# A new order of the mixer's instructions, and the widest pooling group summed by TensorE

**Trace summary.** The page is one execution under the profiler, slowest core; times in us unless marked ns, Lnnn a source line. Parts: engine busy times, 40 slices in busy tenths (PEclk is TensorE's granted clock), DMA queues, the critical chain, the costliest instruction groups (busy, mean ns, idle before and its releaser), DMA issues.

```text
span 871.8 us, 12972 instructions; the slowest of 8 cores (864.7 to 871.8 us)
## 1 busy us (share of the span) xinstructions
PE 743.6 (85%) x3800; PEld 346.3 (40%) x3800; DVE 535.2 (61%) x809; ACT 451.1 (52%) x860; POOL 266.9 (31%) x315
## 2 busy tenths in 40 slices
PE   0179596897678658599999999999999999999996
PEld 0034222343233334245545454454545444444442
DVE  0025383369597786668888888888888842232232
ACT  3026753667857657466666666666666631211111
POOL 2001281344543734124344434333343320000000
PEclk9989787898989969799999999999999999999999
DMA  9999939343665416852164261212120263224221
GB/s 185 169 168 213 206 67 184 59 161 108 151 205 121 113 71 175 168 146 50 24 122 80 47 117 27 47 26 49 26 49 2 49 181 121 97 97 144 97 97 72
DMA packets 58533, 93.52 MB, mean 107 GB/s; under 512 B 29632, under 2 KB 38220, under 8 KB 57440
## 3 DMA queue, kind: packets, MB, share of 16 engines
q0 software_dynamic: 10848, 35.52, 24.5%
q1 hardware_dynamic: 47064, 55.56, 21.6%
q10 hardware_dynamic: 552, 1.62, 0.6%
HBM read 101.87 MB, written 19.53 MB: 139 GB/s over the span
## 4 chain that ended last, share of the span: by engine, by line
PE 70%; DVE 8%; DMA 7%; issue 7%; ACT 6%; POOL 1%; DVEq 0%; another core or an unknown queue 0%; ACTq 0%; POOLq 0%; SPq 0%
PE ps L597 36%; PE ps L620 17%; DMA sb_stage<-w_ada 4%; PE ps L495 4%; PE ps L434 3%; PE ps L476 2%; DVE sb_rt L1216 2%; DMA modscr<-sb_SC 2%; PE ps L538 1%; PE ps L432 1%; DVE sb_thi L1194 1%; DMA sb_wu<-w_up 1%; PE ps L611 1%; DVE sb_thi L1176 1%; PE ps L558 1%
## 5 line engine op out<-in xcount | busy, mean ns | idle before, releaser
L597 PE MATMUL ps<-sb_h2raw,sb_wu 128*128 128x512 bf16 (+1 forms) x1760 | 335.5, 353 | 2.0 <-ACT sb_h2raw L745 1.7
L597 PEld LDWEIGHTS ps<-sb_h2raw,sb_wu 128*128 128x128 bf16 x1760 | 166.0, 97 | 171.0 <-issue 5.4
L1506 POOL TENSOR_TENSOR sb_fT<-sb_acc 128x510 bf16<-128x510 f32 (+1 forms) x110 | 122.4, 1113 | 221.0 <-ACT sb_acc L894 175.6
L1261 DVE SCALAR_TENSOR_TENSOR sb_acc<-ps,sb_vecs,sb_acc 128x510 f32<-128x510 f32 (+1 forms) x220 | 142.7, 667 | 52.7 <-ACT sb_acc L890 52.7
L890 ACT ACTIVATE sb_acc<-ps,sb_beff,sb_vecs 128x510 f32<-128x510 f32 x176 | 133.5, 777 | 72.4 <-PE ps L597 71.9
L1265 DVE SCALAR_TENSOR_TENSOR sb_acc<-ps,sb_vecs,sb_acc 128x510 f32<-128x510 f32 (+1 forms) x220 | 136.4, 662 | 0.1
L620 PE MATMUL ps<-sb_wdA,sb_fT 128*128 128x512 bf16 x576 | 126.9, 379 | 0.0
L1277 DVE SCALAR_TENSOR_TENSOR sb_rt<-ps,sb_stats,sb_G 128x1024 f32<-128x1024 f32 x16 | 20.5, 1284 | 110.6 <-ACT sb_stats L700 110.6
L620 PEld LDWEIGHTS ps<-sb_wdA,sb_fT 128*128 128x128 bf16 x576 | 56.4, 98 | 68.0
L558 PE MATMUL ps<-sb_w_out_sb,sb_mixT 128*128 128x512 bf16 x272 | 64.9, 397 | 18.5 <-DVE sb_rt L1216 17.2
L901 ACT ACTIVATE sb_rt<-ps 128x1024 f32<-128x1024 f32 x16 | 16.4, 1024 | 121.9 <-PE ps L620 121.9
(11 more groups left out here) (180 smaller groups left out, 787.8 us busy)
## 6 DMA issues: line engine op xcount, KB each, us to landing
sb_stage<-w_ada POOLq DMA_DIRECT2D x6, 2048.0 KB, 59.2
sb_wu<-w_up POOLq DMA_DIRECT2D x22, 512.0 KB, 5.1
sb_x1l<-x1scr SPq DMA_DIRECT2D x17, 512.0 KB, 4.0
yp<-sb_x1l SPq DMA_DIRECT2D x16, 512.0 KB, 2.9
sb_xn<-xp SPq DMA_DIRECT2D x11, 512.0 KB, 8.3
sb_wdA<-w_down POOLq DMA_DIRECT2D x3, 1536.0 KB, 14.7
sb_xr<-xp SPq DMA_DIRECT2D x8, 512.0 KB, 5.5
x1scr<-sb_xr SPq DMA_DIRECT2D x8, 512.0 KB, 4.5
```

Of the source, the lines that this page charges most:

```text
L597: ins = pe.matmul(ps[:, u_bank(n) + h, 0:N], lhsT=wu[:, j % 4, kk, h, :], rhs=h2T[:, kk, c0:c0 + N], start=(kk == 0), stop=(kk == 7))
L1261: c[h] = ch.inc(v.scalar_tensor_tensor(out=a, in0=u_ps(n, h, 1), scalar=v_ffn(h, j, 1), in1=a, op0=ALU.mult, op1=ALU.add))
L1506: g.tensor_tensor(out=fT[:, j, c0:c0 + N], in0=acc[:, n % 3, 0, 0:N], in1=acc[:, n % 3, 1, 0:N], op=ALU.mult).then_inc(g_f, 1)
```

**Timings so far.**

| | before |
|---|---|
| time, median of 3 runs | 875.12 us (874.96 to 876.63) |
| profiled execution, its own time | 873.38 us |
| span of its slowest core | 871.8 us (all cores 864.7 to 871.8) |
| busy TensorE, VectorE | 743.6 us, 535.2 us |
| busy ScalarE, GpSimd | 451.1 us, 266.9 us |
| TensorE busy in 210 to 260 us | 38.22 of 50 us |
| VectorE busy in 210 to 260 us | 39.06 of 50 us |
| TensorE busy in 410 to 800 us | 390 of 390 us |
| first long run of feed-forward matmuls on the chain | from 394.13 us |

**Computes.**

```python
def _multiscale_pool(u, buf, pos0):
    ...
    for g, w in enumerate(POOL_WINDOWS):          # (2, 4, 8, 16)
        ...
        cnt = jnp.minimum(pos + 1, w).astype(jnp.float32)[None, :, None]
        outs.append((end[..., sl] - start) / cnt)
    mean = jnp.concatenate(outs, axis=-1)
    return (mean - u.astype(jnp.float32)).astype(u.dtype), ext_raw[:, T:]

def _layer(...):
    h = _rms(x, g_pre1) * (1 + sc1) + sh1
    u = jnp.einsum('btd,de->bte', h, w_in)
    xb, gb, pb = u[..., :LRU_W], u[..., LRU_W:2 * LRU_W], u[..., 2 * LRU_W:]
    xc, new_conv = _causal_dwconv(xb, conv_buf, w_conv, b_conv)
    hr, h_last = _rglru(xc, h0, w_a, b_a, w_i, b_i, lam)
    lru_out = hr * jax.nn.gelu(gb)
    pz, new_pool = _multiscale_pool(pb, pool_buf, pos0)
    pz = jnp.einsum('btgi,gij->btgj', pz.reshape(B, T, POOL_GROUPS, POOL_GW), w_pool)
    ...
    m = jnp.einsum('bte,ed->btd', jnp.concatenate([lru_out, pz], axis=-1), w_out)
    x = x + ga1 * _rms(m, g_post1)
    h2 = _rms(x, g_pre2) * (1 + sc2) + sh2
    ...  # ConvFFN: up, causal conv, gelu gate, down, residual
```

**Patch.** The last pooling group takes the form of the other three: ScalarE copies its projection to a bf16 buffer with a halo of 15 rows, and TensorE sums 16 shifted views (and the row itself, negated) in PSUM; in the first tile a small matmul corrects the first 15 rows. GpSimd's adds and its `pzin` buffer go. On ScalarE the squares of the next tile's third and fourth row blocks stand earlier, and the reciprocal roots of both norms stand directly behind the first function of the second table; the first square of the output projection comes ahead of two decays. On VectorE a residual stands ahead of each pair of scans, and the first convolution of the next tile, with half of the products, ahead of scans 2 and 3. GpSimd casts that convolution after two of its four state copies.

```diff
@@ -143,12 +143,11 @@
...
         mixT = at("mixT", 108096, [128, 8, TM], BF16)
-        pzin = at("pzin", 116288, [128, TM], BF16)
-        ub = [at("ub0", 117312, [128, 1 + TM + 7], BF16), at("ub1", 118368, [128, 3 + TM + 5], BF16), at("ub2", 181920, [128, 7 + TM + 1], BF16)]
-        wps = at("wps", 119424, [128, 3, 128], BF16)
-        wpn = at("wpn", 139648, [128, 3, 128], BF16)
-        ramp = at("ramp", 182976, [128, 2, 8])
-        lead = at("lead", 183040, [128, 3, 8], BF16)
+        ub = [at("ub0", 117312, [128, 1 + TM + 7], BF16), at("ub1", 118368, [128, 3 + TM + 5], BF16), at("ub2", 181920, [128, 7 + TM + 1], BF16), at("ub3", 179808, [128, 15 + TM + 1], BF16)]
+        wps = at("wps", 116288, [128, 4, 128], BF16)
+        wpn = at("wpn", 139648, [128, 4, 128], BF16)
+        ramp = at("ramp", 182976, [128, 2, 16])
+        lead = at("lead", 183104, [128, 4, 16], BF16)
         gg = at("gg", 120384, [128, 4, TM])
@@ -513,22 +502,16 @@
...
                 need(v_wp, 1)
-                if g == 3:
-                    pe.wait_ge(g_pz, k + 1)
-                else:
-                    need(g_hp, 4 * k + g + 1)
-                    need(a_P, 4 * k + g + 1)
+                need(g_hp, 4 * k + g + 1)
+                need(a_P, 4 * k + g + 1)
                 if k == 0:
                     need(a_bc, 3)
-                    need(v_pz, min(g, 2) + 1)
+                    need(v_pz, g + 1)
                 if k < NPT:
...
                     need(a_P, 4 * NT)
-                if g == 3:
-                    pe.matmul(ps[:, z_bank(k, g), 0:N], lhsT=wpool_sb[:, g, :], rhs=pzin[:, 0:N], start=True, stop=True).then_inc(p_Z, 1)
-                    return
                 TS = seqs(k)[2]
@@ -756,30 +739,20 @@
...
                 need(v_init, 1)
-                if g < 3:
-                    w = 2 ** (g + 1)
-                    need(g_hp, 4 * k + g + 1)
-                    need(p_Z, 4 * (k - 1) + g + 1)
-                    if k < NPT:
-                        need(v_bin, 3)
-                        if k == NPT - 1:
-                            act.activation(out=stM[:, PP + g * 15:PP + g * 15 + 15], in_=ps[:, 2 + g, TM - 15:TM], func=AF.Identity, bias=bF[:, 8 + g, 0:1])
-                        act.activation(out=ub[g][:, w - 1:w - 1 + TM], in_=ps[:, 2 + g, :], func=AF.Identity, bias=bF[:, 8 + g, 0:1]).then_inc(a_P, 1)
-                        return
-                    act.wait_ge(v_sb, 8 + g + 1)
-                    need(g_tp, tails(NPT, g))
-                    new = stM[:, SP_ + g * 240: SP_ + (g + 1) * 240].rearrange("p (s r) -> p s r", r=15)[:, :, 7:15]
-                    act.copy(out=new, in_=v3(ps[:, 2 + g, 0:N], k))
-                    act.copy(out=ub3(k, g)[:, :, w - 1:w - 1 + TS], in_=v3(ps[:, 2 + g, 0:N], k)).then_inc(a_P, 1)
-                    return
-                need(g_pz, k)
-                need(g_tp, tails(k - 1, 3))
+                w = 2 ** (g + 1)
+                need(g_hp, 4 * k + g + 1)
+                need(p_Z, 4 * (k - 1) + g + 1)
                 if k < NPT:
                     need(v_bin, 3)
-                    act.activation(out=extp[:, 15:15 + TM], in_=ps[:, 2 + g, :], func=AF.Identity, bias=bF[:, 8 + g, 0:1]).then_inc(a_P, 1)
-                else:
-                    act.wait_ge(v_sb, 8 + g + 1)
-                    act.copy(out=pool3(k, g)[:, :, 15:15 + TS], in_=v3(ps[:, 2 + g, 0:N], k)).then_inc(a_P, 1)
+                    if k == NPT - 1:
+                        act.activation(out=stM[:, PP + g * 15:PP + g * 15 + 15], in_=ps[:, 2 + g, TM - 15:TM], func=AF.Identity, bias=bF[:, 8 + g, 0:1])
+                    act.activation(out=ub[g][:, w - 1:w - 1 + TM], in_=ps[:, 2 + g, :], func=AF.Identity, bias=bF[:, 8 + g, 0:1]).then_inc(a_P, 1)
+                    return
+                act.wait_ge(v_sb, 8 + g + 1)
+                need(g_tp, g + 1)
+                new = stM[:, SP_ + g * 240: SP_ + (g + 1) * 240].rearrange("p (s r) -> p s r", r=15)[:, :, 7:15]
+                act.copy(out=new, in_=v3(ps[:, 2 + g, 0:N], k))
+                act.copy(out=ub3(k, g)[:, :, w - 1:w - 1 + TS], in_=v3(ps[:, 2 + g, 0:N], k)).then_inc(a_P, 1)
 
@@ -958,7 +931,10 @@
                 tanh(k, 2)
                 if k >= 1:
                     evZ(k - 1, 2)
+                    sq1(k + 1, 2)
                 evP(k, 0)
+                if k >= 1:
+                    sq1(k + 1, 3)
                 evP(k, 1)
                 tanh(k, 3)
                 if k == 0:
@@ -984,34 +960,32 @@
                     evG(1, 0)
                     continue
                 evZ(k - 1, 3)
+                rstd1(k + 1, 2, 2)
+                if k >= 2:
+                    rstd2(k - 2, 2)
                 decay(k, 0)
                 decay(k, 1)
                 evP(k, 2)
                 evP(k, 3)
-                sq1(k + 1, 2)
-                sq1(k + 1, 3)
-                rstd1(k + 1, 2, 2)
-                if k >= 2:
-                    rstd2(k - 2, 2)
+                sqW(k - 1, 0)
+                rstdW(k - 1, 0, 1)
                 decay(k, 2)
                 decay(k, 3)
-                sqW(k - 1, 0)
-                rstdW(k - 1, 0, 1)
                 mult(k, 0)
                 sqW(k - 1, 1)
                 rstdW(k - 1, 1, 1)
                 mult(k, 1)
+                sq2(k - 1, 0)
                 sqW(k - 1, 2)
                 rstdW(k - 1, 2, 1)
                 evX(k + 1, 0)
-                sq2(k - 1, 0)
                 sq2(k - 1, 1)
                 rstd2(k - 1, 0)
-                sqW(k - 1, 3)
-                rstdW(k - 1, 3, 1)
                 sq1(k + 2, 0)
                 sq1(k + 2, 1)
                 rstd1(k + 2, 0, 2)
+                sqW(k - 1, 3)
+                rstdW(k - 1, 3, 1)
                 evG(k + 1, 0)
             sq2(NPT - 1, 2)
             sq2(NPT - 1, 3)
@@ -1123,10 +1097,10 @@
...
                 v.wait_ge(d_wpool, 16)
-                for g in range(3):
+                for g in range(4):
                     v.tensor_scalar(out=wps[:, g, :], in0=wpool_sb[:, g, :], scalar1=1.0 / 2 ** (g + 1), scalar2=None, op0=ALU.mult)
                 v.tensor_scalar(out=wpn[:, 0, :], in0=wpool_sb[:, 0, :], scalar1=-0.5, scalar2=None, op0=ALU.mult)
-                v.tensor_scalar(out=wpn[:, 1:3, :], in0=wpool_sb[:, 1:3, :], scalar1=-1.0, scalar2=None, op0=ALU.mult).then_inc(v_wp, 1)
+                v.tensor_scalar(out=wpn[:, 1:4, :], in0=wpool_sb[:, 1:4, :], scalar1=-1.0, scalar2=None, op0=ALU.mult).then_inc(v_wp, 1)
 
@@ -1327,6 +1301,7 @@
                     btA(k, q)
                 if k == 0:
                     pool_lead(2)
+                    pool_lead(3)
                     n1(1, 0)
                     n1(1, 1)
                 n1(k + 1, 2)
@@ -1340,19 +1315,21 @@
                 resid(k - 1, 0)
                 btB(k, 0)
                 btB(k, 1)
+                resid(k - 1, 1)
                 scan(k, 0)
                 scan(k, 1)
                 if k == 0:
                     ev_ada(2)
-                resid(k - 1, 1)
+                resid(k - 1, 2)
+                mix(k, 0)
+                mix(k, 1)
+                conv_of(k + 1, 0)
                 btB(k, 2)
                 btB(k, 3)
                 scan(k, 2)
                 scan(k, 3)
-                resid(k - 1, 2)
-                conv_of(k + 1, 0)
-                for q in range(4):
-                    mix(k, q)
+                mix(k, 2)
+                mix(k, 3)
                 resid(k - 1, 3)
             n2(NPT - 1, 0)
             n2(NPT - 1, 1)
@@ -1386,61 +1363,20 @@
...
                     src = stM[:, SP_ + c * 240: SP_ + (c + 1) * 240].rearrange("p (s r) -> p s r", r=15)
-                if c < 3:
-                    h = 2 ** (c + 1) - 1
-                    need(p_Z, 4 * (k - 1) + c + 1)
-                    if 0 < k < NPT:
-                        need(a_P, 4 * (k - 1) + c + 1)
-                        src = ub[c][:, TM:TM + h].unsqueeze(1)
-                    else:
-                        src = src[:, :, 15 - h:15]
-                    g.tensor_copy(out=ub3(k, c)[:, :, 0:h], in_=src).then_inc(g_hp, 1)
-                    return
-                need(g_pz, k)
-                need(g_tp, tails(k - 1, 3))
-                g.tensor_copy(out=pool3(k, c)[:, :, 0:15], in_=src).then_inc(g_hp, 1)
-
...
                 else:
...
+                    src = src[:, :, 15 - h:15]
+                g.tensor_copy(out=ub3(k, c)[:, :, 0:h], in_=src).then_inc(g_hp, 1)
+
+            def shift_p(c):
+
+                g.wait_ge(g_hp, 4 * NPT + c + 1)
+                rows = stM[:, SP_ + c * 240: SP_ + (c + 1) * 240].rearrange("p (s r) -> p s r", r=15)
+                g.tensor_copy(out=rows[:, :, 0:7], in_=rows[:, :, 8:15]).then_inc(g_tp, 1)
 
@@ -1545,23 +1481,22 @@
                 halo_p(k, 2)
                 halo_p(k, 3)
                 if k == NPT:
-                    tail_p(k, 0)
-                    tail_p(k, 1)
-                    tail_p(k, 2)
```

(36 more changed lines are left out.)

**Estimate beforehand.** The prediction took the mixer, where two engines alternate as the limit, to bound the kernel; 4.4 lost in iteration 1 less 2 x 4.6 won in iterations 2 and 3 gave -4.8 us, so 870.3 us, range 864 to 877.

**Outcome.** About level: a run takes 0.4% more time than it did.

| | before | after |
|---|---|---|
| time, median | 875.18 us (7 runs) | 878.85 us (7 runs) |
| ratio to before, 95% interval | | 1.004 (1.0028 to 1.0051) |
| profiled execution, its own time | 873.38 us | 878.61 us |
| span of its slowest core | 871.8 us | 877.1 us |

The forecast was 870.3 us (864 to 877), faster; the kernel became 3.7 us slower.

The account below looks back on a forecast made before the run.

Parts of the forecast that it names:

- 4.4 lost in iteration 1: Iteration 1: ScalarE's last pooling copy about 3 us later, decays behind the first square about 1.5: 4.4 us lost.
- 4.6 won in each of iterations 2 and 3: Iterations 2 and 3: earlier norms and unslowed VectorE work bring the next convolution 4.5 to 5 us sooner.
- about cancel: Last iteration: earlier norms and a residual ahead of the second pair of scans, before the weight loads, about cancel.
- the added matmuls at 3.4 us: TensorE's last pooling group grows from one matmul to 17, costing 3.7 us, about 3.4 more.
- the same shape as iteration 2: Iteration 3 was taken to have iteration 2's shape, and so the same gain of 4.5 to 5 us.
- 3.6 were forecast: Iteration 2: VectorE's first products start near 238.1 instead of 241.71, as the norms come 3 us sooner.
- 1.2 were forecast: Iteration 2: from the first products, about 21 us of unslowed VectorE work reach the next convolution near 259.5.
- the 3 us that were forecast for that copy: Iteration 1: ScalarE's last pooling copy waits for the longer matmul group and sits behind the norms, about 3 us.
- The rival named in the prediction: Added matmuls and ScalarE's order: iterations 2, 3 gain nothing, 1 and 4 lose about 3 each; chance of slower 0.15.

Follow-up runs that it names:

- the new order alone: Kernel before with only the new order of ScalarE, VectorE and GpSimd, widest group still summed by GpSimd: 875.1 us, ratio 1.0034; 874.8 over executions of like clock.
- the pooling alone: TensorE sums the widest group, all orders as in the kernel before: 875.53 us, ratio 1.0023; 874.6 over executions of like clock.

**Why the prediction was wrong.**

The prediction was a gain of 4.8 us: 4.4 lost in iteration 1, 4.6 won in each of iterations 2 and 3, nothing in the last. The measured stretches, cut at VectorE's last residual multiplication of each iteration, are 4.5 lost, 4.0 won, 1.1 won and 8.0 lost, with 1.5 us won back on the way into the feed-forward stage.

**The main cause is the last iteration**, where the sample tile is mixed. The step that failed was that earlier norms and a residual put ahead of the second scans "about cancel" there. From the last residual of iteration 3 to the sample tile's last scans the kernel took 31.8 us before and 39.8 after; with two edits in that iteration alone (three small state shifts on GpSimd ahead of the fourth halo copy, and VectorE's order of before) it took 32.9, and the median time, over executions of like clock, fell from 878.6 to 873.1 us (874.2 before the change). Two things add up to it:

- Up to the first residual, 28.2 us instead of 22.2. The prediction had the added matmuls at 3.4 us, but put nothing for them into the last iteration, and did not see what had been tied to them: the fourth group's halo on GpSimd now waits for TensorE to have read the old buffer, the state shifts wait behind it in the same list, and ScalarE's copies, tanh and table load wait for the shifts. With the three shifts ahead of that halo and every matmul in place it took 24.5. Of these 3.7 us 1.7 are TensorE's clock: 48 matmuls of the output projection took 12.30 us after 2.19 us of idle time and 10.62 after 0.28. The Trainium skill, "TensorE: Matmul & The Clock Gate", Part 1, "What's actually happening", gives 1.2 GHz for an idle and 2.4 GHz for a busy engine; the trace agrees, with a granted clock of 0.69 in the first 5.5 us of that projection and 1.00 before the change. With 15 of the 16 shifted matmuls left out there the stretch took 24.9 us, so their own time is on the path as well.
- From the first residual to the scans, 11.7 us instead of 9.5. With VectorE's order of before in that iteration it took 8.5. The prediction saw that the weight loads wait behind these scans, and set the earlier norms against the residual that now stands ahead of them. That residual and the two products behind it fill 3.0 us of VectorE there (350.98 to 353.98), but the first residual waits for the output projection, which came later and not earlier, so there was nothing to set against 3.2 us.

**Iteration 3 was said to have the same shape as iteration 2**, and has not. It prepares the sample tile, which has one block of rows, so the squares that the change moves ahead do not exist in it. Before, its first residual came 27.1 us after the iteration's convolution (264.27 to 291.37), against 32.7 in iteration 2 (205.78 to 238.52); after, both take about 30.8. Before, the convolution and first residual of iteration 2 and the first residual of iteration 3:

```profile
205.78 0.75 DVE L1147 SCALAR_TENSOR_TENSOR sb_xc<-sb_extc,sb_vecs,sb_xc 128x512 f32<-128x512 f32 x1
...
238.52 1.27 DVE L1216 SCALAR_TENSOR_TENSOR sb_rt<-ps,sb_stats,sb_G 128x1024 f32<-128x1024 f32 x1
...
291.37 1.27 DVE L1216 SCALAR_TENSOR_TENSOR sb_rt<-ps,sb_stats,sb_G 128x1024 f32<-128x1024 f32 x1
```

From the last residual of iteration 2 to the first of iteration 3 it took 29.7 us before, 29.6 with the new order alone and 33.5 with the pooling alone. So the earlier norms won nothing there, and the pooling cost 3.8 us. What was won behind it, 21.1 us from the first to the last residual instead of 25.5, paid for that: 55.2 us in all before and 54.2 after.

**Iteration 2 was near**: 4.6 forecast, 4.0 measured. The mechanism is the one stated, earlier norms and an undisturbed VectorE, but in other shares. VectorE's wait for the norms fell by 2.8 us, and without GpSimd's adds two products took 1.49 instead of 2.79 us. The products started 36.5 instead of 38.5 us after the last residual of iteration 1, 2.0 us sooner where 3.6 were forecast; from them to the next convolution it took 20.6 instead of 22.6 us, 2.0 less where 1.2 were forecast. The Trainium skill, "GPSIMD Engine Reference", section 1 "Specifications", says that GpSimd shares its SBUF interfaces with VectorE and that VectorE instructions with two SBUF inputs contend for them; the trace agrees, as the products have two and the residual multiplication, which reads PSUM and SBUF, took 1.27 us both beside the adds and after the change. Before, it is the row at 238.52 above, while GpSimd's adds ran from 237.66 on; after:

```profile
239.59 1.27 DVE L1190 SCALAR_TENSOR_TENSOR sb_rt<-ps,sb_stats,sb_G 128x1024 f32<-128x1024 f32 x1
```

**Iteration 1 was right in size**: 4.4 forecast, 4.5 measured. The first modulation matmuls start at 170.35 instead of 167.06 us, behind ScalarE's last pooling copy, near the 3 us that were forecast for that copy. But the cost is no sum of two parts: iteration 1 took 49.8 us before, 53.9 with the order alone, 53.1 with the pooling alone and 54.3 with both, so either of them alone costs most of it.

**The rival named in the prediction**, a kernel near 880 us because the added matmuls delay every iteration and iterations 2 and 3 gain nothing, is near in time and has part of the account: in the last iteration the matmuls were not paid for, but iterations 2 and 3 gained 5.1 us.

What stays open: 1.2 us of the last iteration with both edits, why the gains of the two halves of the change overlap in iterations 2 and 3, and why iteration 1 has two lengths, about 3 us apart, on different cores of one execution (52.4 to 55.6 us after the change; its 54.3 is the median of both).

**What to carry to other kernels.**

When an operation moves to another engine, look for everything that its old place had kept free: here a halo went into a buffer that TensorE reads, and small copies behind it in a fixed list came to wait for a long group of matmuls. Lay out the first and the last turn of a pipelined loop by themselves: a different tile shape there can take away the gain and leave the cost. A faster engine shows in its stretch; add up all stretches before believing a total.

**What the runs showed that was not expected.**

A wait of 2.2 us ahead of 48 matmuls cost 1.7 us more in the matmuls themselves (12.30 against 10.62 us), nearly as much again as the wait; behind 1.23 us of idle time they took 10.63. Each half of the change by itself left the kernel about level (the new order 874.8 us, the pooling on TensorE 874.6, before 874.2), and the two together took 878.6. And the row of a wait on two semaphores named the wrong engine: ScalarE's 4.75 us in the last iteration are put down to VectorE, and moving three GpSimd copies of 0.74 us in all took them away.
